# Head 0 of an expert retrieval: two PSUM banks, selection straight from PSUM, one store

## The diff under test

Head 0's projection writes its two query halves into two banks (`bank(s)` and `state_ps`), half 0 first, and each half is copied and scored by itself, into two further banks. VectorE takes head 0's maxima and indices from those banks; the copy of head 0's scores to SBUF is gone, and `match_replace` reads PSUM and writes `s_sb`. The first index of every head is made by one operation from the integer indices. The norm scale moves from the copy of the scores to the exponential and its bias. The result is stored by one DMA.

```diff
-            ("score2", 0) in the steps of ScalarE
...
+            elif s == ("wq", 0):
+                act.wait_ge(q0_full, 1)
+                act.activation(q_t[0][:, 0, :], bank(s)[:, 0:P], ACT.Copy).then_inc(q0_out, 1)
+                by_pe(act, s)
+                act.activation(q_t[0][:, 1, :], state_ps[:, 0:P], ACT.Copy).then_inc(main_out["act"], 1)
...
             elif k == "score2":
-                act.wait_ge(hrs_done, 1)
                 by_pe(act, s)
                 act.activation(s_sb[:, 2 * s[1]:2 * s[1] + 2, :]..., bank(s)[:, 0:SW],
-                               ACT.Copy, scale=one(H_RS)).then_inc(misc_out["act"], 1)
+                               ACT.Copy).then_inc(misc_out["act"], 1)
             elif k == "sel":
                 hd = s[1]
+                act.wait_ge(hrs_done, 1)
                 act.wait_ge(best_ready, hd + 1)
-                act.activation(wt[:, ...], fin[:, :], ACT.Exp, bias=sel1[:, hd, 0:1],
+                act.activation(wt[:, ...], fin[:, :], ACT.Exp, bias=sel1[:, hd, 0:1], scale=one(H_RS),
                                accum_out=sel1[:, hd, 1:2]).then_inc(exp_done, 1)
...                                                     TensorE, ("wq", 0)
+                if hd == 0:
+                    for kh in range(2):
+                        read_out(pe, ("hturn", kh))
+                        for i in range(2):
+                            for kd in range(4 * kh, 4 * kh + 4):
+                                mm = pe.matmul((ps, state_ps)[i][:, 0:P], wq[0][:, kd, P * i:P * i + P], h_t[:, kd, :], start=kd == 0, stop=kd == KD - 1)
+                            if kh == 1:
+                                mm.then_inc((q0_full, main_full)[i], 1)
+                    continue
...                                                     TensorE, ("score2", 0)
+                if s[1] == 0:
+                    pe.wait_ge(keys_in, 16)
+                    pe.wait_ge(q0_out, 1)
+                    pe.matmul(ps[:, 0:P], q_t[0][:, 0, :], keys[:, 0, :], start=True, stop=True).then_inc(s0_full, 1)
+                    read_out(pe, LAST_IN_BANK[2])
+                    read_out(pe, ("wq", 0))
+                    pe.matmul(sum_ps[0][:, 0:P], q_t[0][:, 1, :], keys[:, 1, :], start=True, stop=True).then_inc(misc_full, 1)
+                    continue
...                                                     VectorE, ("sel", hd)
-                read_out(dve, ("score2", hd))
-                if hd:
+                keys = [s_sb[:, 2 * hd + r, :] for r in range(2)]
+                scores = [bank(("score2", 0))[:, 0:P], sum_ps[0][:, 0:P]] if hd == 0 else keys
+                if hd == 0:
+                    dve.wait_ge(s0_full, 1)
+                    first8(scores, top, topi, range(0, 1))
+                    by_pe(dve, ("score2", 0))
+                    first8(scores, top, topi, range(1, 2))
+                else:
+                    read_out(dve, ("score2", hd))
                     dve.wait_ge(exp_done, hd)
-                keys = [s_sb[:, 2 * hd + r, :] for r in range(2)]
-                first8(keys, top, topi, range(2))
+                    first8(scores, top, topi, range(2))
+
+                stt(idx[:, PK * hd:PK * hd + 1], topi[:, 0, 0:1], float(NK), topi[:, 1, 0:1], ALU.mult, ALU.add).then_inc(idx_ready, 1)
...
-                stt(chosen[:, 0:1], topf[:, 0, 0:1], float(NK), topf[:, 1, 0:1], ALU.mult, ALU.add)
...
-                dve.tensor_copy(idx[:, PK * hd:PK * hd + 1], chosen[:, 0:1]).then_inc(idx_ready, 1)
...
-                next8(keys, top, topi, range(2))
+                next8(scores, keys, top, topi, range(2), hd)
...
-                        ts(sel1[:, hd, 0:1], fin[:, 0:1], -1.0, None, ALU.mult).then_inc(best_ready, 1)
+                        if hd == 0:
+                            dve.wait_ge(hrs_done, 1)
+                        ts(sel1[:, hd, 0:1], fin[:, 0:1], one(H_RS), -1.0, ALU.mult, ALU.mult).then_inc(best_ready, 1)
...                                                     SyncE, the end
         for j in range(2):
             sp.wait_ge(y_ready[j], 1)
-            sp.dma_start(out[:, j * HALF:(j + 1) * HALF], y[:, j * HALF:(j + 1) * HALF]).then_inc(stored, 16)
-        sp.wait_ge(stored, 32)
+        sp.dma_start(out[:, :], y[:, :]).then_inc(stored, 16)
+        sp.wait_ge(stored, 16)
```

More of the change, by code:

```diff
@@ L176 @@
     ("ascore", 1), ("gate", 3), ("anorm", 0), ("anorm", 1), ("g", 7), ("aturn", 0), ("aturn", 1), ("mix",), ("gate", 4), ("y",), ("gate", 5), ("glu",), ("gturn", 0), ("gturn", 1),
-    ("hnorm",), ("wq", 0), ("score2", 0), ("wq", 1), ("score2", 1), ("wq", 2), ("score2", 2), ("wq", 3), ("score2", 3), ("sel", 0), ("xe",),
+    ("hnorm",), ("wq", 0), ("wq", 1), ("score2", 1), ("wq", 2), ("score2", 2), ("wq", 3), ("score2", 3), ("sel", 0), ("xe",),
     ("wq", 4), ("score2", 4), ("wq", 5), ("score2", 5), ("wq", 6), ("score2", 6), ("wq", 7), ("score2", 7),
@@ L223, in __init__ @@
                 b = bank_of(len(self.no), part)
-                self.no[part], self.bank[part], self.reader[part] = len(self.no), b, readers.get(part[0], "dve")
+                self.no[part], self.bank[part], self.reader[part] = len(self.no), b, "dve" if part == ("score2", 0) else readers.get(part[0], "dve")
                 self.before[part] = last.get(b)
@@ L237, in taken @@
     def taken(s):
-        return [("bu", s[1], 0), ("bu", s[1], 1)] if s[0] == "scan" else [s]
+        return [("bu", s[1], 0), ("bu", s[1], 1)] if s[0] == "scan" else [("score2", 0)] if s == ("sel", 0) else [s]
     @staticmethod
@@ L467, in build_program @@
     max_ready, pinv_ready, anorm_done, mohl_ready, merged_done = sem("max_ready"), sem("pinv_ready"), sem("anorm_done"), sem("mohl_ready"), [sem(f"merged_done{i}") for i in range(2)]
+    q0_full, q0_out, s0_full = sem("q0_full"), sem("q0_out"), sem("s0_full")
     mer_done, hsq_done, hrs_done = sem("mer_done"), sem("hsq_done"), sem("hrs_done")
@@ L873, in _ @@
             elif k == "score2":
-                act.wait_ge(hrs_done, 1)
                 by_pe(act, s)
                 act.activation(s_sb[:, 2 * s[1]:2 * s[1] + 2, :].rearrange("p a b -> p (a b)"), bank(s)[:, 0:SW],
-                               ACT.Copy, scale=one(H_RS)).then_inc(misc_out["act"], 1)
+                               ACT.Copy).then_inc(misc_out["act"], 1)
             elif k == "sel":
                 hd = s[1]
+                act.wait_ge(hrs_done, 1)
                 act.wait_ge(best_ready, hd + 1)
-                act.activation(wt[:, PK * hd:PK * hd + PK], fin[:, :], ACT.Exp, bias=sel1[:, hd, 0:1],
+                act.activation(wt[:, PK * hd:PK * hd + PK], fin[:, :], ACT.Exp, bias=sel1[:, hd, 0:1], scale=one(H_RS),
                                accum_out=sel1[:, hd, 1:2]).then_inc(exp_done, 1)
@@ L947, in weigh @@
                 if n == 0:
+                    read_out(pe, ("score2", 0))
                     for j in range(2):
@@ L1214, in first8, with next8 @@
                 i = dve.max_index(index[:, r, 0:8], vals[:, r, 0:8], src[r])
-            link(i)
-        def next8(src, vals, index, rows):
+            if rows[-1] == 1:
+                link(i)
+        def next8(scores, src, vals, index, rows, hd):
             for r in rows:
-                i = dve.match_replace(src[r], vals[:, r, 0:8], src[r], NEG)
-            link(i)
+                i = dve.match_replace(src[r], vals[:, r, 0:8], scores[r], NEG)
+            if hd == 0:
+                out_done(("score2", 0), i)
+                read_out(dve, ("score2", 0))
+            else:
+                link(i)
             for r in rows:
```

## What the kernel has to compute

```python
h = h + (merged @ w_out[l]).astype(h.dtype)
h = h + _peer(_rms_norm(h, norm_ffn[l]), peer_w_q[l], peer_keys[l], peer_u[l], peer_v[l])
return _rms_norm(h, norm_final)

def _peer(xn, w_q, keys, u_exp, v_exp):          # 8 heads, 2 x 128 keys, top 16, 1024 tokens
    q = (xt @ w_q).reshape(t, PEER_HEADS, 2, PEER_HALF)
    s = jnp.einsum("thcd,hcnd->thcn", q, keys)
    s_top, i_top = lax.top_k(s, PEER_TOPK)
    cand_s = (s_top[:, :, 0, :, None] + s_top[:, :, 1, None, :]).reshape(...)
    cand_i = (i_top[:, :, 0, :, None] * PEER_NKEYS + i_top[:, :, 1, None, :]).reshape(...)
    s_fin, sel = lax.top_k(cand_s, PEER_TOPK)
    idx = jnp.take_along_axis(cand_i, sel, axis=-1)
    w = jax.nn.softmax(s_fin, axis=-1)
    # per token: hid = xb . u_exp[idx];  out = sum(gelu(hid) * w * v_exp[idx])
```

## Baseline

| | us |
|---|---|
| median of 3 runs (lowest to highest) | 657.62 (657.39 to 658.03) |
| the profiled execution: its own time | 658.53 |
| its span, slowest core (all cores) | 656.5 (651.5 to 656.5) |

### Its profile

One profiled execution on the slowest core, in us unless ns is written; L12 is line 12 of the kernel. 1 busy time (PEld: TensorE's weight loads), 2 busy tenths in 40 slices (PEclk: granted clock), 3 DMA queues, 4 the chain that ended last, 5 costly groups with the idle time before them and its releaser, 6 DMA issues.

```text
span 656.5 us, 6483 instructions; the slowest of 8 cores (651.5 to 656.5 us)
## 1 busy us (share of the span) xinstructions
PE 515.8 (79%) x2028; PEld 261.0 (40%) x2046; DVE 453.5 (69%) x1183; ACT 163.8 (25%) x379; POOL 167.7 (26%) x179
## 2 busy tenths in 40 slices
PE   2999999999999898877859649639549759558874
PEld 0464586454455378633323223213214224223331
DVE  3968989786999956297594494494494494495444
ACT  3866743001142012321210221221121121021112
POOL 0125100000500013253624225224323424323300
PEclk9999999999999999997978789888787778887788
DMA  8995379328599939999999999999999999999993
GB/s 236 315 326 187 129 235 271 106 95 290 174 321 341 314 130 292 336 340 346 346 342 310 347 341 341 346 314 343 341 345 346 333 328 341 346 341 345 324 339 146
DMA packets 34738, 191.90 MB, mean 292 GB/s; under 512 B 3984, under 2 KB 4240, under 8 KB 17424
## 3 DMA queue, kind: packets, MB, share of 16 engines
q0 software_dynamic: 18432, 134.23, 59.8%
q1 hardware_dynamic: 15840, 56.66, 26.8%
q10 hardware_dynamic: 432, 0.61, 0.3%
HBM read 190.95 MB, written 0.52 MB: 292 GB/s over the span
## 4 chain that ended last, share of the span: by engine, by line
PE 39%; DMA 23%; DVE 23%; issue 11%; ACT 3%; POOL 1%; SPq 0%; POOLq 0%; DVEq 0%; ACTq 0%
DMA rows<-in_experts,idx 22%; PE main L954 10%; PE main L912 7%; PE main L914 7%; PE main L913 7%; PE main L1141 4%; DVE junk L1606 3%; DVE wf L1248 2%; DMA x_turned<-in_x_turned 2%; DVE match L1592 1%; DVE match L1593 1%; DVE chosen L1594 1%; PE misc L1149 1%; DVE ws L1438 1%; POOL rows L697 1%
## 5 line engine op out<-in xcount | busy, mean ns | idle before, releaser
L954 PE MATMUL main<-rows,diag 128*128 128x512 f32 x508 | 264.8, 684 | 108.5 <-ACT diag L724 108.5
L1606 DVE CUSTOM_DVE_ANT_0 junk<-rows,x_expert 128x1024 f32<-128x1024 f32 x128 | 154.1, 1225 | 123.7 <-DMA rows<-in_experts,idx 123.5
L954 PEld LDWEIGHTS main<-rows,diag 128*128 128x128 f32 x508 | 109.8, 221 | 263.5 <-issue 132.7
L697 POOL DMA_INDIRECT rows<-in_experts,idx x128 | 139.8, 1092 | 247.1 <-PE main L954 187.0
L912 PE MATMUL main<-w,x_turned 128*128 128x512 bf16 (+1 forms) x188 | 66.4, 353 | 13.9 <-DVE w L1244 9.5
L886 ACT ACTIVATE gel<-hid 128x4 f32<-128x4 f32 (+2 forms) x37 | 7.6, 205 | 246.7 <-DVE hid L1606 246.7
L914 PE MATMUL main<-w,x_turned 128*128 128x512 bf16 (+1 forms) x190 | 67.1, 353 | 0.2
L913 PE MATMUL main<-w,x_turned 128*128 128x512 bf16 (+1 forms) x188 | 66.4, 353 | 0.2
L1248 DVE TENSOR_TENSOR wf<-wf 128x1024 bf16<-128x1024 f32 x44 | 56.6, 1363 | 0.2
L724 ACT ACTIVATE diag<-con,fac 128x128 f32<-128x128 f32 x127 | 41.1, 390 | 8.3 <-DVE fac L1207 8.3
L641 POOL TENSOR_SCALAR stat<-stat 128x1 f32<-128x1 f32 (+2 forms) x11 | 5.4, 490 | 121.0 <-ACT x_rows L743 55.5
(11 more groups left out here) (346 smaller groups left out, 590.2 us busy)
## 6 DMA issues: line engine op xcount, KB each, us to landing
wf<-in_weights SPq DMA_DIRECT2D x44, 512.0 KB, 9.4
wf<-in_weights SPq DMA_DIRECT2D x4, 2048.0 KB, 12.1
stage<-in_weights SPq DMA_DIRECT2D x20, 256.0 KB, 9.5
x_turned<-in_x_turned SPq DMA_DIRECT2D x8, 512.0 KB, 8.1
x_rows<-in_x_rows SPq DMA_DIRECT2D x8, 512.0 KB, 9.9
more_stage<-in_weights SPq DMA_DIRECT2D x12, 256.0 KB, 10.3
apart<-in_weights SPq DMA_DIRECT2D x4, 512.0 KB, 7.1
rows<-in_experts,idx POOLq DMA_INDIRECT x128, 21.9
```

The costliest lines, as they stand in the source:

```text
L697: pool.indirect_dma_start(buf[n % NBUF][:, :], None, ins["experts"], bass.IndirectOffsetOnAxis(idx[:, n:n + 1], 0)).then_inc(got[n % NBUF] ...
L954: mm = pe.matmul(sum_ps[j][:, :], diag[:, n % 8, :], buf[n % NBUF][:, D + j * HALF:D + (j + 1) * HALF], start=False, stop=n == LAST - 1)
L1606: dve.tensor_tensor_reduce(junk[:, n % 2, :], buf[n % NBUF][:, 0:D], xe[:, :], 1.0, 0.0, ALU.mult, ALU.add, hid[:, n:n + 1]).then_inc(dott ...
```

## Forecast, written ahead of the run

The prediction took the kernel to be bounded by the gathers of expert rows from 248 us on; 657.6 less 1.1 us for the stream's earlier start and 0.2 for the store gave 656.3 us, range 655.3 to 657.4.

## Measured

Run time stayed within half a per cent, down by 0.21%.

With the change the kernel takes 656.32 us in the median, the kernel before 657.80 us in the same series. The ratio is 0.9979, with a 95% interval of 0.9969 to 0.9989, so it is faster by 0.21%: 1.4 us, between 0.7 and 2.0. (The ratio leaves out two executions of before and three of after that lay 25 to 38 us higher with a die at a lower granted clock, the medians are of all 14 on each side, and without the five they would be 657.69 and 656.05.)

What follows compares the result with a forecast made beforehand.

Steps and rivals of the forecast that it cites:

- The first gather: Start of the expert-row stream: first gather starts 1.7 us earlier; the first two gathers feed the DMA for only 6 us.
- the index in one operation: Chain to the first gather: one operation instead of cast, combine and cast saves 0.7 us.
- The copy of the scores with its hand-over: Head 0's selection, ahead of the maxima: dropping the second copy with its hand-over saves 0.5 us.
- The overlap: Head 0's scoring: hiding the first query half's copy and half the scores and maxima saves about 0.7 us.
- reading PSUM: Head 0's selection: reading PSUM may cost 0.1 to 0.2 us.
- The third gather: Behind head 0's whole selection: about 1.0 us from ahead of the last index search plus 0.1; stream gains 1.1.
- the operations dropped: Selection ahead of the third gather: dropped operations give 0.1 us.
- The gap behind the first two gathers: Stream before the third gather: the rest of the first gather's lead becomes a small gap after two gathers.
- The store: Kernel end: one issue saves 0.4 us, a transfer of double size gives back half: 0.2 us gained.
- TensorE's later projections: Projections after head 0's first: start 0.2 to 0.3 us earlier and hold no gather back.
- The slower side: Over 400 us of saturated transfers: rate lower by 0.8% costs 3.2 us, ending at 659.5; chance of slower 0.07.

## Afterwards

### Why the prediction was right: the stream moved with its third gather

**Main cause.** From head 0's selection on, the kernel is limited by 128 gathers of 1.05 MB, which run at 338 GB/s before and after (windows from 200 to 395 us behind the first projection matmul, mean of 8 cores). The time saved is the transfer time gained before that stream closes: 28 us after the first projection matmul the DMA engines had been busy for 16.45 us before and 18.10 after, 1.65 us more, and had moved 5.38 and 5.94 MB, which is 1.7 us at 338 GB/s. The kernel became 1.4 us faster (0.7 to 2.0). Most of it comes from the third gather, which started 1.44 us earlier. With the third gather alone put back by 2.5 us the kernel lost 2.3 us (the intervals allow 0.9 to 3.8), though the first two gathers stayed where the change puts them. With the first two held until the third's index was there, it lost 5.5 us by the ratios (3.4 to 7.6), near the 6.1 us of two gathers.

**The first gather, forecast 1.7 us earlier, came 2.04 earlier.** 1.3 us are the copy that is gone and the halves that overlap (5.46 us from the first matmul to the last index found, before 6.77; forecast 1.0 to 1.1), 0.73 the index in one operation (0.50 us from there to the gather, before 1.23; forecast 0.7). The copy of the scores with its hand-over was 0.51 us, as forecast. The overlap was put too low: with PSUM's cost in it, it brought 0.8, where 0.7 less 0.1 to 0.2 had been forecast. Part of that is that too much had been allowed for reading PSUM, 0.1 to 0.2 us: the maximum took 0.300 us from PSUM and 0.285 from SBUF, the index search 0.289 and 0.285, together 0.04 us for both halves. The table of the Trainium skill's page "VectorE: DVE Perf Modes", section "The TRN2 errata — SBUF-src ops pay a fixed extra latency per instruction", gives VectorE 120 fixed cycles with a PSUM source and 58 from SBUF. At its 0.96 GHz that would be an estimated 0.06 us more for each; the trace doesn't agree for these operations, and it decides.

**The third gather, forecast 1.1 us earlier, came 1.44 earlier.** The same 1.3 in place of 1.0, and 0.14 in the selection, in place of 0.1. Only 0.04 of this 0.14 are the operations dropped. The other 0.1 was not foreseen: VectorE's scaling of head 0's indices took 0.26 to 0.30 us before and ended, on every core, within 0.005 us of GpSimd's instruction for the second gather. With the change that instruction ends before the scaling starts, and it takes 0.17. With the index made by three operations again, and the gathers later by that, it took 0.25 to 0.29 and ended with the gather's instruction again. The third gather's start is the term by which the sum was too small.

**The gap behind the first two gathers came as forecast.** Where the first data move 1.9 us after the start of the first gather's instruction, on four of the cores, the DMA share falls to 0.1 to 0.4 between 14 and 15 us behind the first matmul, with two gathers served and the third not yet there. If the third gather's 1.44 us count in full, the first gather's extra 0.6 us added the 0.2 by which 1.65 exceeds them. It isn't quite nothing, since on the other four cores the first data take some 3 us and the two transfers last until the third is there. The exact worth of the first gather stays open. Held back by 1.18 us with the third unmoved, it cost 0.1 to 0.2 us of DMA busy time, but 0.7 to 0.8 us in bytes moved by the same point. The kernel that put it back by 0.7 us (with the two stores back as well) and the one that held it for 1.2 us read 0.6 and 0.7 us slower than the whole change, with intervals that overlap.

**The store, forecast at 0.2 us, brought 0.1.** The issue shrank from 0.82 to 0.35 us, but the one transfer of double size lands in 2.6 us in place of 2.1 and 2.4. From the first store issue to the end of the span it is 3.04 us, before 3.16; with the two stores back 3.13 again. The size was half of the term.

**TensorE's later projections** were forecast 0.2 to 0.3 us earlier and harmless. They start 4.56 us after the first matmul, before 4.85, and the ninth gather, which waits for one, starts at 28.4 us, before 29.0.

**The slower side**, a stream rate lower by 0.8% through other timing against the other cores, did not happen: 337.7 GB/s against 338.2 in the full stream.

The sum of the forecast was 1.3 us and the time 656.3; measured were 1.4 us and 656.32. The third gather was put 0.34 us too late and the store 0.1 us too high, which partly cancel; with the measured terms the sum is 1.5 us, and the difference is inside the measurement's own 0.6 us. That the forecast time agrees to 0.02 us is luck: the two errors cancel in part, and the gain is known only as 0.7 to 2.0 us.

### What to carry to other kernels

Where a long saturated transfer stream follows a short latency chain, what counts is how much the stream has moved by the moment from which it has no gap, not the moment of its first byte. Look for the transfer that closes the last gap (here the third, behind a whole selection) and shorten the chain to that one; what a shortcut for the first is worth was not settled here. Measure such a change by what the DMA has done up to a fixed point of the program: that showed 1.65 us clearly, where spans scatter by 2 us. Take busy time and bytes both, as they agreed there but differed (0.1 to 0.2 against 0.7 to 0.8 us) where the first gather alone was held.

### What the runs showed of the hardware

- From the start of the first gather instruction to the first data it takes 1.9 us on some cores and 2.8 to 3.3 on others, in the same run: after, data begin 7.9 us behind the first matmul on four cores and 8.8 to 9.1 on the other four, with the first gather issued at 5.96 on all. Before it was 1.9 on four and 3.0 to 3.3 on four; in a repeat of the whole change 1.9 to 2.0 on six and 2.8 and 3.0 on two. What decides it was not tried. The Trainium skill's page "DMA: Bandwidth & Descriptors", section "Latency and other measured facts", puts the first byte of a GpSimd DMA at about 1 us; behind the end of the gather instruction, which takes 1.22 us, the first data come after 0.7 to 2.1 us here.
- One VectorE operation, the scaling of 128x16 f32 indices, took 0.25 to 0.30 us on all 16 cores of the two traces (before, and the change with index and store undone) in which it started in the last 0.3 us of an indirect gather's instruction on GpSimd, and ended within 0.005 us of that instruction's end. It took 0.17 to 0.18 on the 48 cores of the other six, in five of which no gather's instruction ran beside it. In the sixth, with the first gather held for the second index, it started 0.14 to 0.25 us into the instruction and was not longer. That VectorE waited for the gather is inferred from this pattern; no run varied it alone.
- In the kernel with head 0's two banks undone, the granted clock of four cores fell while the projections ran. On two of them it was 0.87 and 0.83 over 10 us; TensorE had been busy 10.2 of the first 11.3 us of the projections, as on every core. The ninth gather, which waits for a projection, then started some 3 us late: on one of them one projection took 5.12 us in place of 3.74, and the wait before the scores ahead of it was 1.99 in place of 0.58, so the clock is only part of it. These two cores needed 3.6 us more to the store than the other six. The ninth gather's delay alone doesn't explain that, as with the third gather put back two cores had the same delay (31.7 and 32.0 us) and needed 418.6 and 418.8 us to the store, where the other six needed 419.2 in the mean. Only the first two cores had a second fall, 15 us at 0.81 from 36 us on, and between 42 and 50 us their DMA share was 0.93 and 0.86, where the other six cores had 0.98 or more.
